# The order of a pair's score products in the prompt attentions of a hybrid decoder step

**Trace summary.** How to read it: one execution, slowest core, us unless ns; L and a number is a source line. 1 busy time by engine, 2 the same in 40 slices (tenths; PEclk the granted TensorE clock), 3 DMA queues, 4 the chain that set the end, 5 groups by cost and what they waited for, 6 DMA issues and landing times. The chain is left out here.

```text
span 1755.5 us, 31545 instructions
## 1 busy us (share of the span) xinstructions
PE 1586.1 (90%) x12463; PEld 1481.0 (84%) x12465; DVE 786.2 (45%) x1492; ACT 636.8 (36%) x1273; POOL 317.8 (18%) x407
## 2 busy tenths in 40 slices
PE   7998398999999989989985899996898999998997
PEld 6998267899999989979974767664798999998996
DVE  4487573533233223355426575554454233232334
ACT  3532472332222212145525576563334222221222
POOL 3600532300000002210015244440140000000220
PEclk9999598899999999989996689998889999999998
DMA  5532002222322322313334103003222322323221
GB/s 162 137 87 53 2 7 79 60 72 85 94 84 84 93 83 83 85 29 85 97 98 125 49 23 122 2 1 97 73 73 62 94 84 84 92 86 90 86 66 51
DMA packets 246154, 132.45 MB, mean 75 GB/s; under 512 B 41076, under 2 KB 243944, under 8 KB 245864
## 3 DMA queue, kind: packets, MB, share of 16 engines
q1 hardware_dynamic: 242184, 124.24, 24.7%
q0 software_dynamic: 3872, 6.91, 1.4%
HBM read 124.81 MB, written 10.43 MB: 77 GB/s over the span
## 5 line engine op out<-in xcount | busy, mean ns | idle before, releaser
L227 PE MATMUL ps<-x_hi,w_hi 128*128 128x272 f32 x2224 | 465.1, 290 | 10.2 <-DVEq L857 4.2
L231 PE MATMUL ps<-x_hi,w_lo 128*128 128x272 f32 x2224 | 462.7, 290 | 0.0
L229 PE MATMUL ps<-x_lo,w_hi 128*128 128x272 f32 x2224 | 461.2, 289 | 0.0
L237 ACT ACTIVATE w_hi<-w_raw 128x1024 fp32r<-128x1024 f32 (+1 forms) x179 | 199.6, 1115 | 582.8 <-PE ps L231 575.8
L244 DVE TENSOR_TENSOR w_lo<-w_raw,w_hi 128x1024 fp32r<-128x1024 f32 (+1 forms) x167 | 223.9, 1340 | 350.3 <-ACT w_hi L237 350.3
L227 PEld LDWEIGHTS ps<-x_hi,w_hi 128*128 128x128 f32 x2224 | 352.5, 190 | 15.4 <-issue 7.1
L229 PEld LDWEIGHTS ps<-x_lo,w_hi 128*128 128x128 f32 x2224 | 352.3, 190 | 0.0
L231 PEld LDWEIGHTS ps<-x_hi,w_lo 128*128 128x128 f32 x2224 | 349.8, 190 | 0.0
L227 PE MATMUL ps<-h_hi,w_hi 128*128 128x272 f32 x704 | 148.5, 293 | 9.6 <-DVEq L1073 9.6
L231 PE MATMUL ps<-h_hi,w_lo 128*128 128x272 f32 x704 | 147.7, 292 | 0.0
L229 PE MATMUL ps<-h_lo,w_hi 128*128 128x272 f32 x704 | 147.1, 291 | 0.0
(11 more groups left out here) (460 smaller groups left out, 2338.9 us busy)
## 6 DMA issues: line engine op xcount, KB each, us to landing
w_raw<-in_ffn_w_gate SPq DMA_DIRECT2D x44, 512.0 KB, 3.7
w_raw<-in_ffn_w_up SPq DMA_DIRECT2D x44, 512.0 KB, 3.7
w_raw<-in_ffn_w_down SPq DMA_DIRECT2D x32, 704.0 KB, 4.4
w_raw<-in_ab_w_in SPq DMA_DIRECT2D x17, 512.0 KB, 4.2
w_raw<-in_c_w_in SPq DMA_DIRECT2D x13, 512.0 KB, 3.7
w_raw<-in_c_w_in SPq DMA_DIRECT2D x16, 256.0 KB, 3.4
w_raw<-in_c_w_out SPq DMA_DIRECT2D x32, 128.0 KB, 2.8
w_raw<-in_ab_w_in SPq DMA_DIRECT2D x10, 256.0 KB, 3.6
```

Of the source, the lines that this page charges most:

```text
L227: pe.matmul(out, c.w_hi[:, slot, k, :], x_hi[:, k0 + k, cols], start=first, stop=False)
L229: pe.matmul(out, c.w_hi[:, slot, k, :], x_lo[:, k0 + k, cols], start=False, stop=False)
L231: last = pe.matmul(out, c.w_lo[:, slot, k, :], x_hi[:, k0 + k, cols], start=False, stop=end)
L237: return act.activation(c.w_hi[:, slot, 0:kt, :], c.w_raw[:, slot, 0:kt, :], ACT.Copy, scale=scale)
```

**Old kernel.**

| what | value |
|---|---|
| time, median of 3 runs | 1754.81 us (1752.21 to 1755.12) |
| profiled execution, its own time | 1757.18 us |
| profiled execution, span | 1755.5 us |
| TensorE matmul busy, whole span | 1586.1 us (90%) |
| VectorE, ScalarE, GpSimd busy | 786.2, 636.8, 317.8 us |
| first attention, 216 to 257 us: TensorE busy, granted clock | 39.38 of 41 us, 0.91 |
| second attention, 998 to 1045 us | 43.06 of 47 us, 0.78 |
| second attention, 1045 to 1092 us | 44.45 of 47 us, 1.00 |
| second attention, 1092 to 1140 us | 44.36 of 48 us, 1.00 |
| second attention, 1140 to 1190 us | 47.30 of 50 us, 1.00 |

**Task.**

```python
s_s = jnp.einsum('btghd,bgtkd->btghk', qf, k_s) * scale
p_s = masked_softmax(s_s, ok[:, :, :, None, :])
o_s = jnp.einsum('btghk,bgtkd->btghd', p_s, v_s)
...
ok_w = (kp >= 0) & (kp <= t) & (t - kp < WINDOW)
s_w = jnp.einsum('btghd,bsgd->btghs', qf, kw_span.astype(F32)) * scale
p_w = masked_softmax(s_w, ok_w[:, :, None, None, :])
o_w = jnp.einsum('btghs,bsgd->btghd', p_w, vw_span.astype(F32))
```

**Patch.** For a pair, the score products are issued in another order: the high-keys products of both sides, then the low-keys products of both sides, then both masks. The waits for a free bank stand ahead of each side's first product. Short tiles keep their order.

```diff
-                def scores(j):
-                    t = tiles[j]
+                def bank_free(j):
                     if j >= 4:
                         pe.wait_ge(peaked if j - 4 in shorts else exped, j - 3)
...
-                        n = max(t.n, 2 * P)
-                        pe.matmul(S(j)[:, 0:n], t.q, t.keys[0][:, 0:n], start=True, stop=False, skip_group_check=True)
-                        pe.matmul(S(j)[:, 0:n], t.q, t.keys[1][:, 0:n], start=False, stop=False, skip_group_check=True)
-                        c0, w, rhs = t.bias
-                        last = pe.matmul(S(j)[:, c0:c0 + w], c.ident_big[:, :], rhs, start=False, stop=True,
-                                         skip_group_check=True)
-                    last.then_inc(scored, 1)
...
+                def scores(step):
+
+                    if step[0] in shorts:
+                        return short_scores(step[0])
+                    for part in range(2):
+                        for j in step:
+                            t = tiles[j]
+                            n = max(t.n, 2 * P)
+                            if part == 0:
+                                bank_free(j)
+                            pe.matmul(S(j)[:, 0:n], t.q, t.keys[part][:, 0:n], start=part == 0, stop=False, skip_group_check=True)
+                    for j in step:
+                        c0, w, rhs = tiles[j].bias
+                        pe.matmul(S(j)[:, c0:c0 + w], c.ident_big[:, :], rhs, start=False, stop=True,
+                                  skip_group_check=True).then_inc(scored, 1)
...
                 for n in range(len(steps) + VALUE_S):
                     if n < len(steps):
-                        for j in steps[n]:
-                            scores(j)
+                        scores(steps[n])
```

More of the change, by code:

```diff
@@ L1557, in _, with short_scores @@
             def _(pe):
-                def scores(j):
-                    t = tiles[j]
+                def bank_free(j):
                     if j >= 4:
                         pe.wait_ge(peaked if j - 4 in shorts else exped, j - 3)
+                def short_scores(j):
+                    t = tiles[j]
+                    bank_free(j)
                     if late and j == n_t // 2:
                         pe.wait_ge(late_set, len(late.lo))
[L1564 to L1569, removed]
-                                         skip_group_check=True)
-                    else:
-                        n = max(t.n, 2 * P)
-                        pe.matmul(S(j)[:, 0:n], t.q, t.keys[0][:, 0:n], start=True, stop=False, skip_group_check=True)
-                        pe.matmul(S(j)[:, 0:n], t.q, t.keys[1][:, 0:n], start=False, stop=False, skip_group_check=True)
-                        c0, w, rhs = t.bias
-                        last = pe.matmul(S(j)[:, c0:c0 + w], c.ident_big[:, :], rhs, start=False, stop=True,
-                                         skip_group_check=True)
-                    last.then_inc(scored, 1)
@@ new lines, in short_scores @@
+                    for h, (q, hi, lo) in enumerate(t.heads):
+                        o = S(j)[:, 32 * h:32 * h + 32]
+                        pe.matmul(o, q, hi, start=h == 0, stop=False, skip_group_check=True)
+                        pe.matmul(o, q, lo, start=False, stop=False, skip_group_check=True)
+                    pe.matmul(by_head(S(j)[:, 0:256]), c.ident_big[:, :], t.bias, start=False, stop=True,
+                              skip_group_check=True).then_inc(scored, 1)
[4 more added lines that the diff above has]
+                        for j in step:
+                            t = tiles[j]
+                            n = max(t.n, 2 * P)
+                            if part == 0:
+                                bank_free(j)
+                            pe.matmul(S(j)[:, 0:n], t.q, t.keys[part][:, 0:n], start=part == 0, stop=False, skip_group_check=True)
+                    for j in step:
+                        c0, w, rhs = tiles[j].bias
+                        pe.matmul(S(j)[:, c0:c0 + w], c.ident_big[:, :], rhs, start=False, stop=True,
+                                  skip_group_check=True).then_inc(scored, 1)
```

**After the run.** New time over old: 1.0066, so slower.

| what | before | changed |
|---|---|---|
| time, median of 9 runs each | 1754.81 us (1748.36 to 1760.46) | 1761.66 us (1757.62 to 1769.74) |
| ratio to before, with its 95% interval | | 1.0066 (1.0044 to 1.0089): slower |
| profiled execution, its own time | 1757.18 us | 1768.35 us |
| profiled execution, span | 1755.5 us | 1766.7 us |
| first attention, first score product to end of last value product | 216.9 to 259.5 us, 42.5 us | 216.7 to 259.4 us, 42.7 us |

The changed kernel is slower, by under 1%. The ratio is an estimate over the runs of both kernels and not the quotient of the two medians, which is 1.0039. The profiled execution of the changed kernel is one of its longer ones, so its 11.2 us over the span of before is read as a place, not as the size: the first attention takes 0.2 us more, the second 11.6 us.

What follows compares the result with a forecast made beforehand. The matmul engine was taken to set the pace in both attentions, if the four score banks come free in time. 5.2 us gained less 2.4 and 0.5 is about 2.3 us, so 1752.5 us, range 1748 to 1757.

Steps and rivals of the forecast that it cites:

- 0.8 us more at the lower clock: Extra saving on TensorE for the stretch at the lower clock, perhaps 0.8 us, on top of 4.4 us from 80 pairs.
- 0.5 us in narrow pairs: Loss in the narrow steps of the first blocks, said to lose a little too, say 0.5 us.
- the second side's first product would no longer stand behind a mask: In each pair, the second side's high-keys product follows a long product, costing 0.12 us instead of 0.17; about 0.055 us per pair.
- the first side would be later by 0.25 to 0.3 us: First side's scores complete only after both sides' products, so its peak, exponential and the copy behind come 0.25 to 0.3 us later.
- the second turn waits for a copy behind an exponential: Next step's second turn waits for ScalarE's copy behind the exponential; such waits sum to 9.0 us over 16 occurrences before.
- the steps behind a short tile have no slack: The eight steps that follow a short tile have no slack, so each loses 0.3 us.
- the size of the loss behind short tiles: Eight steps that follow a short tile lose 0.3 us each, 2.4 us in all.
- The gross gain: TensorE in both attentions: 0.055 us in each of 80 pairs, 4.4 us, plus perhaps 0.8 us; about 5.2 us.
- The strongest way to a slower end: Later first side reaches TensorE in half of 80 steps: 40 x 0.3 = 12 us, less 5.2 gained, giving 1761.6 us.

**Why the forecast of a small gain was wrong.**

Forecast was 1752.5 us, in a range of 1748 to 1757: 5.2 us saved on TensorE (0.055 us in each of 80 pairs, since the second side's first product no longer stands behind a mask, and 0.8 us more at the lower clock), less 2.4 us lost behind short tiles and 0.5 us in narrow pairs. Measured was a loss: 1761.66 us against 1754.81 us, a ratio over all runs of 1.0066 (1.0044 to 1.0089).

A pair is two tiles, its two sides, that TensorE scores in one step. The second attention has eight blocks, and each starts with a short tile, which is a step by itself, and goes on with eight pairs, narrow ones (up to 256 keys) in blocks 1, 2, 5 and 6 and wide ones (384 or 512 keys) in the others. A turn is the transposes of one tile's probabilities on TensorE; it needs a bank that a copy on ScalarE or VectorE frees.

**The main cause of the outcome.** The new order completes the first side's scores only after both sides' products. In the three pairs behind each of the eight short tiles of the second attention, TensorE soon waits for work that stands behind those very scores in the programs of ScalarE and VectorE: for the first two pairs in the same step, for the third in the step after it. With the new order kept only in these 24 of 80 pairs, the kernel took 1763.73 us against 1750.6 us before on the same chip (1.0066, 1.0040 to 1.0091), the whole loss as far as these intervals, some 4 us either way, can tell; with the old order put back only there it took 1751.16 us (1.0011, 0.9993 to 1.0030). With the old order everywhere and only the report of the first side held back to the pair's end it took 1770.25 us (1.0100, 1.0067 to 1.0134), so the lateness is enough for such a loss, whatever the order on TensorE.

**How the wait comes about.** ScalarE copies the transposed tile of four tiles ago behind the exponential of the newest tile. With two tiles in each step, the copy that TensorE needs next has a whole step to be done. A short tile is a step of one tile: behind it, the count of four tiles points one tile further on, and the copy that TensorE's second turn needs stands behind the exponential of the first side that TensorE has scored in this same step. Before the change the chain from score to copy took so long that TensorE waited 0.96 us there (seventh block); the peak now starts 0.33 us later, counted from the pair's first product, and the wait is 1.30 us. When the copies were put ahead of the exponential (or the peak) in those places, the step behind the seventh short tile fell to 2.46 us with the new order and 2.45 us with the old, from 3.89 and 3.56 us, and the kernels took 1744.23 and 1739.96 us against 1749.86 us before. The Trainium skill, "TensorE: Matmul & The Clock Gate", section "Architectural detail: the array is 16× 32×32, not 1× 128×128", says that ScalarE and VectorE take their instructions strictly in order and only TensorE pulls weight loads ahead. The traces agree: the copy started at 1145.53 us, as the exponential of 1144.96 us and 0.58 us ended, though its transposes had ended at 1142.78 us.

**What of the forecast held.** That the second side's first product would no longer stand behind a mask and save 0.055 us: a pair of 256 columns went from 0.93 to 0.87 us. That the first side would be later by 0.25 to 0.3 us: 0.33 us at 384 columns. That the second turn waits for a copy behind an exponential, and that the steps behind a short tile have no slack. (The forecast says that one product per pair moves and that the wait falls in the next step; the second side's high-keys product moves forward and the first side's mask back, and behind a short tile the wait falls in the same step.)

**The step that failed: the size of the loss behind short tiles.** It was counted as eight steps of 0.3 us, 2.4 us. There are three such waits behind each short tile, not one: the second turn of the first step, the value products of the second (they wait for VectorE's copy, which stands behind a peak) and the turns of the fourth, since the third issues no value products and is too short. In the seventh block these steps grew by 0.33, 0.35 and 0.42 us, in the eighth by 0.46, 0.46 and 0.53 us, in the fifth by 0.23, 0.25 and 0.30 us. In the sixth, read from the kernel with the new order only behind short tiles, since the changed kernel's clock fell there, they grew by 0.19, 0.24 and 0.24 us. Two blocks have each of these four widths, which makes some 8 us for the eight blocks by estimate, not 2.4 us.

**The gross gain was oversized too.** 0.055 us in each of 80 pairs assumed that TensorE sets the pace in all. The 16 pairs of the first attention took 42.5 us before and 42.7 us after, although the granted clock rose from 0.92 to 0.96; in two kernels with the copies of the second attention moved, whose traces have full clock there, they took 41.26 us with the old order and 42.56 us with the new. So the forecast's gain there was, in these traces, a loss of 1.3 us, with no short tile near: waits for ScalarE's copies again, 1.0 and 1.9 us. In the wide blocks of the second attention, pairs outside the three waits gained 0.05 to 0.08 us or, every second one at 384 columns, nothing. In the narrow ones every second pair lost 0.2 us (1.68 to 1.89 us in the fifth block), since the second of two turns now waits for its copy. Over the five blocks at full clock in both traces, gains and losses left 0.92 to 1.16 us lost in each, which would be 8.2 us for eight.

**A part that the forecast left out: the clock.** TensorE's granted clock fell to half for 10 us in the sixth block of the changed kernel's trace. That block lost 3.67 us, where the fifth, with half the keys, lost 0.99 us and no block at full clock more than 1.16 us: by estimate 2.5 to 2.7 us belongs to the clock. In the second trace of the same kernel the block lost 2.85 us.

The strongest way to a slower end that was named gave almost the measured time, 1761.6 us, but by another sum: 40 steps of 0.3 us less 5.2 us, where the traces show 24 steps of 0.2 to 0.5 us, hardly any gain, and the clock. That the two times agree is luck.

**What to carry to other kernels.**

Before an engine's products are put closer together, look at what is reported late by it, and follow the report to the next wait of the same engine: here a result that came 0.33 us later made the wait behind it 0.34 us longer where there was no slack (0.96 to 1.30 us). Lags that are counted in tiles ("copy the tile of four ago") shift where steps have different numbers of tiles; look for the waits right behind the odd step, and count all of them. The wait behind such a step was worth more than the gap that was closed: moving the copies alone, with the old order, gave a ratio of 0.9938 (0.9916 to 0.9959).

**What the runs showed of the hardware.**

The granted clock fell in places where TensorE had no long pause. Windows of the changed kernel, just before, in and after the stretch (us, then busy us of PE, PEld, DVE, ACT and POOL with counts, granted clock, DMA share, GB/s):

```profile
1116.00:1119.60 3.60, 3.51 (x34) 2.93 (x32) 1.29 (x7) 1.62 (x9) 1.34 (x3) 1.00 0.00 0
1119.80:1129.80 10.00, 8.68 (x45) 6.54 (x46) 4.80 (x21) 4.35 (x18) 3.26 (x6) 0.50 0.00 0
1130.20:1134.00 3.80, 3.66 (x39) 2.73 (x39) 2.44 (x10) 2.66 (x13) 1.94 (x4) 1.00 0.02 4
```

Half of full speed is the lower of the two levels, 1.2 GHz. From 1109 us to the fall at about 1119.7 us TensorE ran narrow pairs and a short tile's products of 32 columns, and the timeline marks idle times of 0.25 and 0.21 us; one of 0.79 us stood 13 us before the fall. Such a stretch, past 1050 us in the second attention, is in all five traces in which the order was new, or the report late, right behind the short tiles, 3 to 10 us long, and in none of the three others (before; old order behind short tiles; old order with copies first). So it goes with the later reports, but no run took the clock by itself, and why it fell at that place is open. Nor does a long wait suffice: behind the 1.30 us of the seventh block of the same trace the clock stayed at full speed. The Trainium skill, "TensorE: Matmul & The Clock Gate", section "A second HAM failure mode: psum-queue depth-cycling", tells of a kernel whose clock swings between the two levels because of short, frequent pauses between groups of products. This trace has short pauses ahead of its 10 us at half clock, 0.21 to 0.79 us, but one fall and no swinging, and no run shows that the pauses made it.
